# Sample scores moved in front of the values products, and key norms computed as one 8x264 tile

## What was changed

On TensorE the scores of sample b+1 are issued after the turning of sample b's probabilities and before prompt values and sample values of b; prompt scores of the next unit come last in a slot. VectorE's and ScalarE's orders follow. Sample 2's pages go to ring_a and small, and 12 of them are requested at weight block 4 of the projection; sample 3's go to ring_c and hT. Block C_OUT is loaded after the last sample's values. The squared key norms are no longer summed by four products with a 128x128 block matrix, each giving 128x264; four accumulating products with an 8-column matrix give one 8x264 tile. Floor, root and reciprocal are taken on that tile, and four products with 8 rows spread it to 128x264 tiles inside slots 0 and 1, where VectorE multiplies them from PSUM into kk. The matrices `sum8` and `bc8` were among the constants already. Parts that only rename milestones or move waits accordingly are left out.

```diff
--- before.py
+++ after.py
...
@@ -351,9 +351,9 @@
             if b % RECORDS < 2:
                 return record[b % RECORDS][:, 4 * g:4 * g + 4, :]
             if b % RECORDS == 2:
+                home = ring_a[:].rearrange("p u g k n -> p (u g k n)") if g < 3 else small[:]
+            else:
                 home = ring_c[:].rearrange("p s n -> p (s n)") if g < 3 else hT[:].rearrange("p k n -> p (k n)")
-            else:
-                home = ring_a[:].rearrange("p u g k n -> p (u g k n)") if g < 3 else small[:]
             at = 4 * REC * (g if g < 3 else 0)
             return home[:, at:at + 4 * REC].rearrange("p (j f) -> p j f", j=4)
 
@@ -495,17 +495,22 @@
                         return signal(name).at(2 * (n - first) + 2)
 
             def blocks(layer):
+                def near_pages(b):
+                    sp.sem_inc(signal("record_free").sem, 1)
+                    _, numbers = nc.values_load_multi_w_load_instructions(
+                        page_table[0:1, b * JS:b * JS + NEAR], engines=(mybir.EngineType.SP,))
+                    for j, page in enumerate(numbers):
+                        signal(f"past_loaded{b % RECORDS}").by(
+                            sp.dma_start(pages(b, j // 4)[:, j % 4, :], t["pages"][layer, page]))
+
                 for n in range(C_BLOCKS):
+                    if n == C_RING_A:
+                        near_pages(2)
                     if n == C_OUT:
-                        for b in range(2, NS):
+                        for b in range(3, NS):
                             sp.wait_ge(*(signal("pv_ready").at(b - 3) if b > 3 else signal("proj_ready").at(18)))
-                            sp.sem_inc(signal("record_free").sem, 1)
-                            _, numbers = nc.values_load_multi_w_load_instructions(
-                                page_table[0:1, b * JS:b * JS + NEAR], engines=(mybir.EngineType.SP,))
-                            for j, page in enumerate(numbers):
-                                signal(f"past_loaded{b % RECORDS}").by(
-                                    sp.dma_start(pages(b, j // 4)[:, j % 4, :], t["pages"][layer, page]))
-                        sp.wait_ge(*signal("pv_ready").at(7))
+                            near_pages(b)
+                        sp.wait_ge(*signal("pv_ready").at(NS))
                         sp.sem_inc(signal("record_free").sem, 1)
 
                     if n != C_EARLY:
@@ -564,9 +569,8 @@
                 wait_apart(pool, signal("shifted").at(RW))
                 stored.by(pool.dma_start(t["o_shift"][layer], shift_out))
                 for b in range(2, NS):
-                    wait_apart(pool, signal("pv_ready").at(b - 3) if b > 3 else signal("proj_ready").at(18))
-                    if b == 3:
-                        wait_apart(pool, signal("qlat_ready").at(H))
+                    wait_apart(pool, signal("pv_ready").at(b - 3) if b > 3 else
+                               signal("qlat_ready").at(H) if b == 2 else signal("proj_ready").at(18))
                     _, numbers = nc.values_load_multi_w_load_instructions(
                         page_table[0:1, b * JS + NEAR:b * JS + JS], engines=(mybir.EngineType.Pool,))
                     for j, page in enumerate(numbers):
@@ -838,15 +842,23 @@
                 signal("wa_ready").by(mm(bank[6 + n % 2][:, 0:NT], sw("wa_up")[64 * i:64 * i + 64, j * P:j * P + P],
                                          lora[64 * i:64 * i + 64, :]))
 
-            def key_norm(j):
-
+            def key_norms():
+
+                sums = c("sum8", NJ)
+                pe.wait_ge(*signal("kk_squared").at(1))
+                pe.wait_ge(*signal("wa_out").at(7))
+                for j in range(NJ):
+                    last = mm(bank[6][0:H, 0:NT], sums[:, j, :], w2[:, j, :], j == 0, j == NJ - 1)
+                signal("kk_norm").by(last)
+
+            def key_spread(j):
+
+                back = c("bc8", NJ)
                 if j == 0:
-                    pe.wait_ge(*signal("kk_squared").at(1))
-                if j < 2:
-                    pe.wait_ge(*signal("wa_out").at(7 + j))
-                else:
-                    pe.wait_ge(*signal("kk_norm_out").at(j - 1))
-                signal("kk_norm").by(mm(bank[6 + j % 2][:, 0:NT], c("blk"), w2[:, j, :]))
+                    wait_apart(pe, signal("kk_inverse").at(1))
+                if j >= 2:
+                    wait_apart(pe, signal("kk_scaled").at(j - 1))
+                signal("kk_spread").by(mm(bank[6 + j % 2][:, 0:NT], back[0:H, j, :], kk_root))
 
             def mixing():
 
@@ -880,9 +892,8 @@
                     if 9 <= n < 13:
                         gate(2 * n - 18)
                         gate(2 * n - 17)
-                    if n in (13, 15):
-                        key_norm(n - 13)
-                        key_norm(n - 12)
+                    if n == 13:
+                        key_norms()
 
                 pe.wait_ge(*signal("cq_ready").at(1))
                 pe.wait_ge(*signal("proj_out").at(18))
...
@@ -1031,35 +1042,37 @@
 
                 units = len(UNITS)
                 pe.wait_ge(*signal("qlat_out").at(H))
-                for m in range(NS + LAG):
-                    b = m - LAG
-                    if b >= 0:
-                        scores(b)
+                scores(0)
+                prompt_scores(0)
+                for b in range(NS):
                     if b == NS - 1:
                         fresh()
                         turn_vectors()
                         pe.wait_ge(*signal("gate_out").at(1))
                         gate_rows(2)
-                    if m < units:
-                        prompt_scores(m)
-                    if 0 < m <= units:
-                        prompt_turn(m - 1)
-                    if m == units:
+                    if 0 < b <= units:
+                        prompt_turn(b - 1)
+                    if b == units:
                         pe.wait_ge(*signal("score_out").at(units))
                         pe.wait_ge(*signal("gd_ready").at(1))
                         gate_rows(0)
-                    if b >= 0:
-                        turn(b)
-                    if b == NS - 1:
+                    turn(b)
+                    if b < NS - 1:
+                        scores(b + 1)
+                    else:
                         tp(bank[0][0:NS, 0:P], s_bias)
                         signal("stats_turned").by(tp(bank[0][0:NS, P:2 * P], s_sum))
                         pe.wait_ge(*signal("olat_out").at(units))
                         wait_apart(pe, signal("sv_tok_ready").at(1))
                         up_values(0)
-                    if 0 < m <= units:
-                        prompt_values(m - 1)
-                    if b >= 0:
-                        values(b)
+                    if 0 < b <= units:
+                        prompt_values(b - 1)
+                    values(b)
+                    if b < 2:
+                        key_spread(2 * b)
+                        key_spread(2 * b + 1)
+                    if b + 1 < units:
+                        prompt_scores(b + 1)
                 up_values(1)
                 wait_apart(pe, signal("s_weights").at(1))
                 signal("weights_turned").by(
...
@@ -1619,11 +1632,9 @@
                     run(gate[:, first + 1, :], bank[GATE_BANKS[first + 1]][:, 0:NT], done="gate_out")
 
                 units = len(UNITS)
-                for m in range(NS + LAG):
-                    b = m - LAG
-                    if b >= 0:
-                        shares(b)
-                    if b == NS - 1:
+                shares(0)
+                for m in range(NS):
+                    if m == NS - 1:
                         act.wait_ge(*signal("sv_turned").at(1))
                         run(sv_tok[0:6 * NS, :], bank[3][0:6 * NS, 0:512], done="sv_tok_ready")
                         gate_rows(2)
@@ -1634,13 +1645,14 @@
                         turned(m - 1)
                     if m < units:
                         exponentials(m)
+                    if m < NS - 1:
+                        shares(m + 1)
                     if m == units:
                         decay_powers(0)
-                    if b >= 0:
-                        act.wait_ge(*signal("pv_ready").at(b + 1))
-                        run(s_o[:, b, :], bank[4][:, 0:CL], done="o_rows")
                     if 0 < m <= units:
                         latents(m - 1)
+                    act.wait_ge(*signal("pv_ready").at(m + 1))
+                    run(s_o[:, m, :], bank[4][:, 0:CL], done="o_rows")
                     if m == units:
                         gate_rows(0)
                     if m == 0:
@@ -2011,15 +2023,11 @@
                     if NJ <= j < 2 * NJ:
                         i = j - NJ
                         ts(kk[:, i, :], kc[:, i, :], v("k_k", i), ALU.mult, done="kk_raw" if i == NJ - 1 else None)
-                    if n in (9, 11):
-                        for i in range(n - 9, n - 7):
```

(75 more changed lines are left out.)

## The computation

```python
# RWKV group: 8 heads of 64 channels, the key direction is normalised per head
kk = heads(k * k_k)
kk = kk / jnp.maximum(jnp.linalg.norm(kk, axis=-1, keepdims=True), 1e-12)
b_h = kk * a_h
...
# MLA group, sample tokens: each attends to its own 2048 past tokens, held in 16 pages of 128
s_past = mla_scores(q_lat, q_rope, ckv_past, kr_past)
s_new = jnp.where(causal, mla_scores(q_lat, q_rope, c_new, kr_new), -jnp.inf)
pr = jax.nn.softmax(jnp.concatenate([s_past, s_new], axis=-1), axis=-1)
return (jnp.einsum('bhqk,bkc->bqhc', pr[..., :P], ckv_past)
        + jnp.einsum('bhqk,bkc->bqhc', pr[..., P:], c_new))
```

## The kernel as it stood

| what | before |
|---|---|
| median of 3 runs | 1684.0 us (1683.94 to 1687.09) |
| span of the profiled execution | 1685.6 us |
| PE busy | 1638.0 us (97%), 15034 instructions |
| DVE busy | 1154.9 us (69%) |
| ACT busy | 375.1 us (22%) |
| granted TensorE clock, mean | 0.992 |

### Profiler output for the unedited kernel

One profiled execution on the slowest core, in us unless ns is written; L12 is line 12 of the kernel. 1 busy time (PEld: TensorE's weight loads), 2 busy tenths in 40 slices (PEclk: granted clock), 3 DMA queues, 4 the chain that ended last, 5 costly groups with the idle time before them and its releaser, 6 DMA issues.

```text
span 1685.6 us, 39858 instructions
## 1 busy us (share of the span) xinstructions
PE 1638.0 (97%) x15034; PEld 1490.6 (88%) x15034; DVE 1154.9 (69%) x2219; ACT 375.1 (22%) x974; POOL 110.7 (7%) x156
## 2 busy tenths in 40 slices
PE   7999999999999999999999999999899999999997
PEld 6999998668887889999999999876798878899997
DVE  7887746788581338887788876567777520688877
ACT  3221013552101312220022210144420023122200
POOL 0000000224000000000000000002320000000000
PEclk9999999999999999999999999999999999999999
DMA  7543832851267454452544546338404683454443
GB/s 270 192 163 145 278 126 105 260 199 45 102 252 275 155 199 151 157 211 94 213 171 174 204 139 244 117 123 280 159 4 175 233 298 125 175 175 164 154 146 112
DMA packets 70151, 293.40 MB, mean 174 GB/s; under 512 B 8577, under 2 KB 35394, under 8 KB 41714
## 3 DMA queue, kind: packets, MB, share of 16 engines
q1 hardware_dynamic: 60386, 235.33, 39.6%
q0 software_dynamic: 9616, 56.16, 9.1%
HBM read 282.86 MB, written 8.59 MB: 173 GB/s over the span
## 4 chain that ended last, share of the span: by engine, by line
PE 90%; DVE 6%; issue 1%; ACT 1%; DVEq 0%; ACTq 0%
PE bank L679 48%; PE bank L424 37%; DVE arena L1794 3%; PE bank L1086 2%; PE bank L427 1%; PE bank L861 1%; ACT arena L1488 1%; DVE sq L1794 0%; DVE arena L1809 0%; DVE rstd L1838 0%; DVE sq L1812 0%; PE bank L1074 0%; DVE hT L1794 0%; DVE xT L1794 0%; DVE arena L1806 0%
## 5 line engine op out<-in xcount | busy, mean ns | idle before, releaser
L679 PE MATMUL bank<-arena 128*128 128x132 f32 x3104 | 392.6, 276 | 0.0
L679 PEld LDWEIGHTS bank<-arena 128*128 128x128 f32 x3104 | 369.9, 190 | 0.8 <-ACT sq L1512 0.7
L1794 DVE TENSOR_TENSOR arena<-arena 128x512 f32<-128x512 f32 (+6 forms) x467 | 247.5, 530 | 58.1 <-ACT arena L1517 40.2
L1512 ACT ACTIVATE sq<-bank 128x132 f32<-128x132 f32 (+1 forms) x352 | 107.5, 308 | 441.6 <-PE bank L679 439.3
L424 PE MATMUL bank<-arena 64*64 64x64 f32 (+5 forms) x3568 | 185.1, 270 | 9.2 <-DVE arena L1794 4.8
L424 PEld LDWEIGHTS bank<-arena 64*64 64x64 f32 (+3 forms) x3568 | 147.1, 137 | 41.0 <-issue 25.6
L679 PE MATMUL bank<-hT,arena 128*128 128x132 f32 x1344 | 179.1, 276 | 4.4 <-ACT sq L1512 4.4
L424 PE MATMUL bank<-arena,ring_c 128*128 128x264 f32 (+1 forms) x768 | 174.0, 385 | 1.4 <-ACT arena L1488 1.4
L424 PEld LDWEIGHTS bank<-arena,ring_c 128*128 128x128 f32 x768 | 144.9, 190 | 28.6 <-issue 5.1
L679 PEld LDWEIGHTS bank<-hT,arena 128*128 128x128 f32 x1344 | 164.2, 190 | 5.1 <-issue 2.6
L679 PE MATMUL bank<-arena,ring_b 128*128 128x132 f32 x1408 | 166.9, 276 | 0.0
(11 more groups left out here) (174 smaller groups left out, 1634.9 us busy)
## 6 DMA issues: line engine op xcount, KB each, us to landing
ring_c<-in_blocks SPq DMA_DIRECT2D x56, 1024.0 KB, 4.9
ring_a<-in_ffn_gu SPq DMA_DIRECT2D x46, 1024.0 KB, 4.9
arena<-in_ffn_gu SPq DMA_DIRECT2D x40, 1024.0 KB, 4.8
ring_b<-in_ffn_down SPq DMA_DIRECT2D x32, 1024.0 KB, 5.0
arena<-in_pages SPq DMA_DIRECT2D x112, 144.0 KB, 3.5
ring_b<-in_ffn_down SPq DMA_DIRECT2D x16, 768.0 KB, 4.8
arena<-in_mem_k POOLq DMA_DIRECT2D x8, 1024.0 KB, 7.9
arena<-in_mem_v POOLq DMA_DIRECT2D x8, 1024.0 KB, 6.7
```

The lines of the kernel that those rows point to most:

```text
L679: last = nc.tensor.matmul(out, tile_of(weights, k), rhs, start=start and k == 0, stop=stop and k == len(operands) - 1, skip_group_check=True)
L1512: signal(f"copied{k}").by(nc.scalar.activation(out, in_, ACT.Copy), times)
L1794: chain(nc.vector.tensor_tensor(out, a, b, op), out_of(done))
```

## Measured

The kernel needs nearly the same time, 0.21% more.

The changed kernel takes 1688.85 us (median of 20 runs, 1685.53 to 1692.96); the kernel before took 1685.06 us in the same comparison (20 runs, 1681.91 to 1688.95). The ratio is 1.0021, 95% interval 1.0014 to 1.0029: slower by 3.5 us by the ratio (0.21%) and by 3.8 us between the medians, where 5 us less was predicted, and outside the predicted range.

The account below looks back on a forecast made before the run. TensorE was taken to set the pace of the eight attention slots per layer (busy 6.61 of 7.2 us). The terms -4 + 2.1 - 0.5 = -2.4 us a layer, -5 us over two, gave 1679.0 us, range 1671 to 1685.

Parts of the forecast that it names:

- putting the next sample's scores ahead of the values would close the waits inside a slot: Attention slots: over 2 us of independent products let the largest reduction, the exponential and the copy finish behind work.
- 4 of 5.3 us of standing time a layer would go: Attention slots: TensorE stands still some 5.3 us a layer in short waits; 4 us of it expected to go.
- strongest way to the other side: Attention slots: waits move (VectorE's row maxima before the copy, scores before pages), spreads paid in full; 1688 us; slower 0.13.
- the spreading products cost 2.1 us a layer: Inside the slots: four added TensorE products per layer, two 264-column ones taking 1.06 us together, cost 2.1 us.
- four summing products only replace four, at no cost: Key norms on TensorE: the four summing products only replace four, with no term in the sum.
- a lighter VectorE is worth 0.5 us a layer: Last slots: VectorE about 6 us lighter but not the bound, perhaps 0.5 us a layer through earlier maxima.
- moved pages could hold back a weight block by a microsecond: Projection: sample 2's pages load there, leaving the slots' transfer crowd; a weight block could wait a microsecond; transfers not decisive.
- the granted clock would stay as it was: Whole kernel: not stated in the prediction, whose sum has no term for the clock.

## Review

### Why the prediction was wrong

The change made the kernel 3.5 us slower (ratio 1.0021) instead of 5 us faster. The main cause is twofold, and both halves were shown by taking them out. The new key norms cost 3 to 5 us: with the norms as before and the rest of the change kept, the kernel ran at 1.0001 of the kernel before, and with the norms alone at 1.0029. The new order of the slots, which should have paid for them, gave nothing in the timed runs, because it laid bare a wait: with the old norms and the first gate rows evicted ahead of three exponentials on ScalarE, the order alone ran at 0.9971, 4.9 us below the kernel before. The six timed kernels as a table of ratios, each with an interval of about 0.001 on either side, and behind it the length of the attention stage of layer 2 in the one profile of each, where the granted clock was 1.00 in all six:

| | old order | new order | new order, gate rows first |
|---|---|---|---|
| old norms | 1; 58.47 us | 1.0001; 57.34 us | 0.9971; 56.58 us |
| new norms | 1.0029; 59.44 us | 1.0021; 57.89 us | 0.9995; 56.61 us |

Down each column the norms add 0.0029, 0.0020 and 0.0024. Across, the order is worth 0.0001 and 0.0008 with the wait, within the noise, and about 0.003 without it. The stage shows the same signs in smaller sizes: the order saves 1.1 to 1.6 us of it even with the wait and 1.9 to 2.8 us without, and the norms add 1.0, 0.6 and 0.0 us.

**That putting the next sample's scores ahead of the values would close the waits inside a slot: right.** A middle slot went from 7.2 to 6.7 us with TensorE busy for all of it.

**That 4 of 5.3 us of standing time a layer would go: wrong, and here the prediction failed first.** In layer 2 it fell from 5.28 to 2.84 us, by 2.4, and in layer 1 from 5.69 to 2.84, by 2.85. The prediction added up the idle time of the slots before and asked of each gap whether the moved products fill it; it did not ask what those products had covered at the place that they left. In slot 7 they had stood between the end of slot 6 and gate products that wait for ScalarE. With them gone, TensorE waits 1.83 us for two evictions of gate rows, which ScalarE reached only after sample 7's exponential (it had stood behind these evictions before), three decay exponentials and two other evictions. The prediction had named such a moved wait as its strongest way to the other side, with 1688 us, but laid it to VectorE's row maxima and to the pages. It was neither in the changed kernel: VectorE itself stood idle for 0.95 us until sample 7's scores were there, and TensorE waited for no pages.

**That the spreading products cost 2.1 us a layer: right as TensorE's work.** Each pair of 264-column products took 1.15 us, 2.3 us a layer, and TensorE's busy time in the stage of layer 2 grew by 1.86 us. The stage itself grew by less, 1.0 us with the norms alone and 0.6 us in the new order, as part of these products stands where TensorE had waited. Replacing them by a constant tile in the kernel that has the norms alone, whose keys then lack their norm, won back 3.0 us of 4.9. The Trainium skill, "TensorE: Matmul & The Clock Gate", section "Step-by-step: what each phase is for", says that the time to load weights goes by the columns and that the row count doesn't matter; the trace agrees for load and product together, 1.15 us with 8 rows and 1.16 us with 128.

**That four summing products only replace four, at no cost: slightly wrong.** The projection took 0.3 us more in layer 1 of every kernel with the new norms, and 0.56 us more in layer 2 of the changed kernel.

**That a lighter VectorE is worth 0.5 us a layer: not seen in the time.** It did become 6.1 us a layer lighter, but the kernel that has this and no spreading products ran at 1.0011 of the kernel before. Its stage of layer 2 was 0.26 us shorter (58.21 against 58.47). VectorE had been busy 5.50 of 7.2 us in a slot and released TensorE in none of the long waits.

**That moved pages could hold back a weight block by a microsecond: not seen in the changed kernel.** The only wait for a block in the projections of all profiles, of 0.2 us, is in layer 2 of the changed kernel with its gate rows moved. With the old norms, pages did become a bound late in the stage: TensorE waited 0.7 us for those of sample 7 in layer 1 with the new order alone, and 2.4 us for those of samples 6 and 7 with the gate rows moved as well. In the changed kernel as it is, no wait for pages appears there.

**That the granted clock would stay as it was: put at nothing without a reason.** The sum has no term for it. The mean granted clock of the 20 timed executions was 0.9908, and 0.9926 and 0.9930 in 27 and 26 executions of the kernel before in other comparisons. That is some 2 to 3.5 us (an estimate: 1.0 us of span per 0.001 in 140 timed executions, 1.7 us if priced by the 1.69 us that 3.4 us at half clock cost the output projection). Read from the stages of its one profile, the changed kernel should have come out about 1 us below the kernel before; with the clock, and 0.4 us that every kernel with spreading products spent outside the span from the first to the last instruction, that becomes some 1.4 to 3 us above, where 3.5 us were measured.

**What stays open.** Whether the change makes low stretches more frequent, and by which of its parts, isn't shown. The clocks of the kernel before come from other comparisons than those of the changed kernel, and neither half alone is clearly below the kernel before: 0.9924 for the norms alone and 0.9923 for the order alone, against 0.9926. Single profiles don't tell: the profile of the changed kernel has 34 us at 1.2 GHz before its last 10 us, that of the kernel before 20 us, those of the variants 7 to 48 us. The norms alone give 2.2 us by the stages of the trace, 2.8 us between the medians and 4.9 us by the ratio, with an interval from 2.9 to 6.9 us. The order alone shortens the stage of layer 2 by 1.1 us but not the timed kernel (1.0001, within 0.001; 1.0 us less between the medians). The moved wait is worth 4.4 us by the timed ratios and about half of that by the trace. Why the kernels with spreading products need 0.4 us more outside the span is open too.

### What to carry to other kernels

When independent work is moved ahead to fill waits, look at the slot that it leaves, the last of the loop above all: it may have covered another wait there, and an engine that is 22% busy can still set the end of that stage by its order of work. A smaller intermediate (8x264 instead of four times 128x264) saves only on the engines that shrink; if it must be spread back by products, it is paid for on TensorE, and where TensorE bounds the kernel that is a loss however light the others become. It can still cost less than its products where they fall into a wait: here 2.3 us of them lengthened a stage by 1.0 us or less. Two halves that are independent should be timed apart: here one was worth 4.9 us after a move of one line, and the other cost 3 to 5 us.

### What the runs showed of the hardware that had not been expected

The granted clock fell to 1.2 GHz in stretches (3.4, 6.8 and once 27.3 us long), at other places from one profile to the next, and not only behind idle time. Before the low 6.8 us at the start of the output projection (from 448.9 us on, 0.50) TensorE had been busy for all of the 3.4 us before; before those at 844.6 us (0.52) it had been busy for 0.56 of 3.4 us, and before the 27.3 us for 2.68 of 3.4 us. The same 176 chunk products took 13.58 us in one layer and 24.29 us in the next, where one stretch lasted 27.3 us; the first 6.8 us of the output projection ran low in one kernel and 3.4 us in another with the same program there.

Runs of one kernel are spread over some 7 us: 1681.91 to 1688.95 us for the kernel before. Much of this spread goes with the clock: in 140 timed executions the span and the mean granted clock, each taken against the mean of its kernel, had a correlation of -0.87, at 1.0 us for 0.001. The Trainium skill, "TensorE: Matmul & The Clock Gate", section "Part 1: The HAM clock gate", says that the monitor runs freely and doesn't start anew with the kernel, so that the same kernel shows different counts of slow products from run to run. It says so of the start of a kernel; the profiles here differ in the same way in its middle. A change of 0.2% in a kernel of this kind can't be judged by one profile, nor its stages by their sum, until the low stretches are set apart; the clocks of all timed executions are the better witness.
